# Encoder block: another way to the norms of q and k, and another order of the mixer stages

### Which function is being tuned?

```python
qkv = jax.nn.silu(centred_depthwise_conv(jnp.concatenate([q_a, k_a, v_a], axis=-1), conv_w))
q_a, k_a, v_a = jnp.split(qkv.astype(F32), [GDN_QK, 2 * GDN_QK], axis=-1)
...
q_a = l2norm(to_heads(q_a, GDN_DK)) * (GDN_DK ** -0.5)
k_a = l2norm(to_heads(k_a, GDN_DK))
...
o_fwd = gated_delta_chunked(q_a, k_a, v_a, g[0], beta[0])
o_bwd = flip(gated_delta_chunked(flip(q_a), flip(k_a), flip(v_a), flip(g[1]), flip(beta[1])))
...
def l2norm(t):
    return t * lax.rsqrt(jnp.sum(t * t, axis=-1, keepdims=True) + EPS)
```

### Which lines change?

The squares of q and k are now made by GpSimd ahead of the `norm` stage, from the channel-major tiles, and summed over the channels by TensorE against a column of ones; only k and v are transposed. TensorE waits in `norm` for GpSimd's two products. `sub1` and `sub2` wait for all that was issued before them on VectorE, ScalarE and GpSimd; before, they left the newest VectorE and GpSimd instruction out. The list of stages is built anew: `norm` and `gram` have no rest behind them, the first and the third batch may start one pair earlier, the attention scores of the next head come ahead of `pT` of this one, and the second q block is projected ahead of k and v. Two gate tiles and two expert buffers change places.

```diff
--- before.py
+++ after.py
@@ -58,7 +58,7 @@
 
 BLOCKS = [("q", OFF_Q, 0), ("k", OFF_K, 0), ("v", OFF_V, 0), ("z", OFF_Z, 0), ("z", OFF_Z + NB, 1),
           ("aq", OFF_AQ, 0), ("aq", OFF_AQ + NB, 1),
-          ("k", OFF_K + NB, 1), ("v", OFF_V + NB, 1), ("q", OFF_Q + NB, 1),
+          ("q", OFF_Q + NB, 1), ("k", OFF_K + NB, 1), ("v", OFF_V + NB, 1),
           ("ak", OFF_AK, 0), ("ak", OFF_AK + NB, 1), ("av", OFF_AV, 0), ("av", OFF_AV + NB, 1)]
 BLOCKS += [("ga", OFF_GA + NB * i, i) for i in range(4)] + [("gd", OFF_GD + NB * i, i) for i in range(4)]
 QKV_THERE = (3, 10)
@@ -70,7 +70,7 @@
 
 
 LEVELS = 6
-GDN = {"norm": (4, 3, 0), "decay": (4, 3, 1), "gram": (5, 0, 0), "first": (0, 1, 1)}
+GDN = {"norm": (3, 2, 2), "decay": (4, 3, 1), "gram": (5, 0, 0), "first": (0, 1, 1)}
 for _l in range(1, LEVELS):
     GDN[f"lt{_l}"] = (1, 1, 1) if _l <= 2 else (0, 1, 0)
     GDN[f"sub{_l}"] = (2, 0, 1) if _l < LEVELS - 1 else (1, 0, 0)
@@ -79,8 +79,7 @@
 ATT = {"score": (10, 4, 0), "pT": (0, 1, 0), "pv": (3, 0, 0)}
 ATT_END = {"norm": (2, 1, 0), "turn": (0, 1, 0)}
 GDN_BATCHES = HEADS // 2
-RESTS = [{"norm": 1, "gram": 1, "out": 2}] * 2 + [{"norm": 1, "out": 2}] * 2
-ATT_RESTS = {"norm": 3, "pv": 1}
+RESTS, ATT_RESTS = {"out": 2}, {"norm": 4}
 
 
 DIAG = 7
@@ -124,10 +123,9 @@
 
 ATT_STAGES = [((0, "score"), ATT["score"])]
 for _a in range(HEADS):
-    ATT_STAGES.append(((_a, "pT"), ATT["pT"]))
     if _a < HEADS - 1:
         ATT_STAGES.append(((_a + 1, "score"), ATT["score"]))
-    ATT_STAGES.append(((_a, "pv"), ATT["pv"]))
+    ATT_STAGES += [((_a, s), ATT[s]) for s in ("pT", "pv")]
 ATT_STAGES += [((HEADS, s), ops) for s, ops in ATT_END.items()]
 
 
@@ -143,21 +141,17 @@
             order.append(("pair", b, s))
             if conv:
                 order.append(conv.pop(0))
-            if gdn and (gdn[0][1] < 2 or b >= GDN_AGAIN):
-                todo = gdn if (b, s) >= (GDN_AGAIN if gdn[0][1] >= 2 else MIX_FROM, TAPS + 1) else None
+            if gdn and (gdn[0][1] < 2 or b >= GDN_AGAIN) and (b, s) >= (MIX_FROM, TAPS):
+                todo = gdn if b != GDN_AGAIN and gdn[0][1] < 2 or b > GDN_AGAIN or s >= TAPS else None
             else:
                 todo = att if b >= ATT_FROM and not gdn else None
             if rest:
                 rest -= 1
             elif todo:
-                stage = todo.pop(0)
-                order.append(stage)
-                if stage[0] == "gdn":
-                    rest = RESTS[stage[1]].get(stage[2], 0)
-                elif stage[1:] == (0, "score"):
-                    rest = 2
-                elif stage[1] == HEADS or stage[1] < HEADS - 1:
-                    rest = ATT_RESTS.get(stage[2], 0)
+                order.append(todo.pop(0))
+                rest = RESTS.get(order[-1][2], 0) if order[-1][1] < HEADS else ATT_RESTS.get(order[-1][2], 0)
+                if order[-1][0] == "att" and order[-1][2] == "score":
+                    rest = int(order[-1][1] < HEADS - 1)
         order.append(("end", b, 0))
         if BLOCKS[b][0] in CONV:
             conv = [("conv", b, k) for k in range(TAPS + 1)]
@@ -213,9 +207,8 @@
 
 
 PIECE = 2048
-GATES_APART = EXTRA
-EARLY_SLOTS = [8192, 10240, 20480, 22528, 0]
-MERGED_SLOTS = [EXTRA, 2048, 4096, 6144, 18432]
+EARLY_SLOTS = [8192, 10240, 20480, 22528, EXTRA]
+MERGED_SLOTS = [0, 2048, 4096, 6144, 18432]
 UNIT_SLOTS = [UNIT_RING + UNIT * i for i in range(3)]
 STAGE_SLOTS = [ROUNDED + R_STAGE + STAGE * i for i in (4, 0, 2)]
 PART_SLOTS = [H2 + 4096, H2 + 6144]
@@ -391,13 +384,13 @@
         def gate(br, k):
 
             n = 4 * br + k
-            return at((QKV + 1024, QKV, GATES_APART, GATES_APART + 1024, *range(2048, 6144, 1024))[n], 4 * T)
+            return at(QKV + 1024 * n if n < 2 else 1024 * (n - 2), 4 * T)
 
         ya, yd = at(YA, HEADS, T), at(YD, HEADS, T)
 
 
 
-        g_sq = at(G_KS, 2, 2 * T)
+        g_sq = at(G_KS, 2, 2, T)
         g_E, g_LT, g_AT, g_UT, g_T, g_TT, g_Z = (
             at(o, 2, 2, 2, CH) for o in (G_E, G_LT, G_AT, G_UT, G_T, G_TT, G_Z))
         g_EG, g_XV, g_XK, g_KS, g_U = (at(o, 2, 2, 2, P) for o in (G_EG, G_XV, G_XK, G_KS, G_U))
@@ -751,21 +744,22 @@
                 elif s == "first":
                     pe.wait_ge(gdn_sem["act"], gdn_count.value("act", (b, s)))
                     pe.wait_ge(gdn_sem["dve"], gdn_count.value("dve", (b, "gram"), 4))
-                elif s in ("sub1", "sub2"):
-                    pe.wait_ge(gdn_sem["act"], gdn_count.value("act", (b, s)))
-                    pe.wait_ge(gdn_sem["dve"], gdn_count.value("dve", (b, s), -1))
-                    pe.wait_ge(gdn_sem["pool"], gdn_count.value("pool", (b, s), -1))
                 else:
-                    wait_part(pe, gdn_sem, gdn_count, "pe", (b, s))
+                    wait_part(pe, gdn_sem, gdn_count, "pe", (b, s), {"pool": 2} if s == "norm" else {})
                 heads = (2 * b, 2 * b + 1)
                 single = dict(start=True, stop=True)
                 if s == "norm":
 
                     pe.wait_ge(block_out, QKV_THERE[b // 2])
-                    for k, src in enumerate((qT, kT, vT)):
+                    for k, src in enumerate((kT, vT)):
                         for h in range(2):
                             for t in range(2):
-                                last = turn(mix(k, 2 * h + t), src[:, heads[h] % 4, t * P:(t + 1) * P], ident)
+                                turn(mix(k, 2 * h + t), src[:, heads[h] % 4, t * P:(t + 1) * P], ident)
+                    for qk in range(2):
+                        for h in range(2):
+                            for t in range(2):
+                                n = qk * 4 + h * 2 + t
+                                last = mm(mix(2)[:, n:n + 1], g_sq[:, qk, h, t * P:(t + 1) * P], ones[:, 0:1], **single)
                 elif s == "decay":
 
                     if b == 0:
@@ -1224,12 +1218,9 @@
                     act.wait_ge(chunk_used, KC * (b + 1))
                     if kind == "ga" and i == 0:
 
-                        act.wait_ge(gdn_sem["pe"], gdn_count.value("pe", (GDN_BATCHES - 1, "norm"), 1))
-                    if kind == "ga" and i == 1:
-
                         act.wait_ge(gdn_sem["pe"], gdn_count.value("pe", (GDN_BATCHES - 1, "first")))
                         act.wait_ge(gdn_sem["pool"], gdn_count.value("pool", (GDN_BATCHES - 1, "lt3")))
-                    if kind == "gd" and i == 0:
+                    if kind == "ga" and i == 2:
 
                         for e in ("dve", "pool", "pe"):
                             act.wait_ge(gdn_sem[e], gdn_count.total[("dve", "act", "pool", "pe").index(e)])
@@ -1248,10 +1239,8 @@
             def gdn_stage(b, s, ahead):
                 act.wait_ge(gdn_sem["pe"], gdn_count.value("pe", (b, s), 1))
                 if s == "norm":
-                    gdn_line(act_(g_sq, banks[:, MIX:MIX + 2, :], ACT.Square))
-                    gdn_line(act_(g_v.rearrange("p a b c -> p (a b c)"), bank(MIX + 2), ACT.Copy))
-                    act.wait_ge(gdn_sem["dve"], gdn_count.value("dve", (b, s), 1))
-                    gdn_line(act_(rn, rn, ACT.Sqrt, bias=eps_c[:, 0:1]))
+                    gdn_line(act_(rn, bank(MIX + 2)[:, 0:8], ACT.Sqrt, bias=eps_c[:, 0:1]))
+                    gdn_line(act_(g_v.rearrange("p a b c -> p (a b c)"), bank(MIX + 1), ACT.Copy))
                 elif s == "decay":
                     gdn_line(act_(g_kT.rearrange("p a b -> p (a b)"), bank(MIX), ACT.Copy))
                     gdn_line(act_(flat(g_EG), m23, ACT.Exp))
@@ -1413,6 +1402,15 @@
 
             def gdn_stage(b, s):
                 here = slice(2 * (b % 2), 2 * (b % 2) + 2)
+                if s == "norm":
+
+                    pool.wait_ge(block_out, QKV_THERE[b // 2] - 1)
+                    for e in ("dve", "act", "pe"):
+                        if gdn_count.value(e, (b, s)):
+                            pool.wait_ge(gdn_sem[e], gdn_count.value(e, (b, s)))
+                    for i, m in enumerate((qT, kT)):
+                        gdn_line(tt_(g_sq[:, i], m[:, here, :], m[:, here, :], ALU.mult))
+                    return
                 if not GDN[s][2]:
                     return
                 pool.wait_ge(gdn_sem["pe"], gdn_count.value("pe", (b, s), 1))
@@ -1563,9 +1561,6 @@
                     dve.wait_ge(chunk_used, KC * (b + 1))
                     if conv_blocks(b) == 4:
 
-                        dve.wait_ge(gdn_sem["pe"], gdn_count.value("pe", (1, "norm"), 1))
-                    if conv_blocks(b) == 6:
-
                         dve.wait_ge(gdn_sem["pe"], gdn_count.value("pe", (1, "first")))
                         dve.wait_ge(gdn_sem["pool"], gdn_count.value("pool", (1, "lt3")))
                 tap = (2, 0, 1, 3, 4)[k]
@@ -1606,10 +1601,8 @@
                 dve.wait_ge(gdn_sem["pe"], gdn_count.value("pe", (b, s), 1))
                 if s == "norm":
                     dve.wait_ge(gdn_sem["act"], gdn_count.value("act", (b, s), 1))
```

(4 more changed lines are left out.)

### What does the profiler show before the change?

How to read it: one execution, slowest core, us unless ns; L and a number is a source line. 1 busy time by engine, 2 the same in 40 slices (tenths; PEclk the granted TensorE clock), 3 DMA queues, 4 the chain that set the end, 5 groups by cost and what they waited for, 6 DMA issues and landing times.

```text
span 1861.2 us, 28783 instructions
## 1 busy us (share of the span) xinstructions
PE 1792.5 (96%) x12183; PEld 1149.6 (62%) x12183; DVE 894.5 (48%) x1495; ACT 545.2 (29%) x899; POOL 71.2 (4%) x48
## 2 busy tenths in 40 slices
PE   7999999999999999999899999999999999999995
PEld 7989999987777787888644344443444433444342
DVE  6875576755656776675323233332333323323233
ACT  5653444534436675454211000000000000000003
POOL 0002020020200000100000000000000000000001
PEclk9999999999999999999999999999999999999998
DMA  6543333333333448675699999999999999999995
GB/s 242 182 160 126 124 118 125 123 115 134 116 127 123 160 158 296 230 286 190 226 422 421 421 421 421 421 421 421 420 421 421 421 421 421 421 420 422 421 421 243
DMA packets 127997, 539.80 MB, mean 290 GB/s; under 512 B 15601, under 2 KB 15867, under 8 KB 78075
## 3 DMA queue, kind: packets, MB, share of 16 engines
q1 hardware_dynamic: 127595, 537.92, 73.5%
q10 hardware_dynamic: 272, 0.01, 0.0%
HBM read 535.80 MB, written 2.10 MB: 289 GB/s over the span
## 4 chain that ended last, share of the span: by engine, by line
PE 44%; DMA 4%; DVE 2%; issue 0%; ACT 0%; SPq 0%; DVEq 0%; ACTq 0%
PE banks L1032 22%; PE banks L1056 11%; PE banks L1018 6%; DMA arena<-in_w_exp_up_dram 4%; PE banks L1073 4%; DVE arena L1904 1%; PE banks L1041 1%; PE banks L1004 0%; ACT arena L1399 0%; SPq L557 0%; DVE arena L1964 0%; DVEq L301 0%; DVE arena L1795 0%; DVE late L1876 0%; DVE arena L1940 0%
## 5 line engine op out<-in xcount | busy, mean ns | idle before, releaser
L666 PE MATMUL banks<-rounded 128*128 128x256 f32 (+1 forms) x1280 | 444.9, 348 | 6.2 <-DVE rounded L1496 6.2
L667 PE MATMUL banks<-rounded 128*128 128x256 f32 (+1 forms) x1280 | 431.5, 337 | 0.0
L668 PE MATMUL banks<-rounded 128*128 128x256 f32 (+1 forms) x1280 | 431.4, 337 | 0.0
L1496 DVE TENSOR_TENSOR rounded<-arena,rounded 128x512 fp32r<-128x512 f32 x480 | 327.6, 710 | 190.0 <-ACT rounded L1183 187.1
L1183 ACT ACTIVATE rounded<-arena 128x512 fp32r<-128x512 f32 x480 | 292.8, 629 | 357.8 <-PE banks L668 340.1
L1032 PE MATMUL banks<-arena 128*64 128x512 f32 x1392 | 367.3, 597 | 2.9 <-DMA arena<-in_w_exp_up_dram 2.8
L1904 DVE SCALAR_TENSOR_TENSOR arena<-banks,arena 128x512 f32<-128x512 f32 x248 | 186.0, 750 | 220.2 <-PE banks L1073 207.3
L666 PEld LDWEIGHTS banks<-rounded 128*128 128x128 f32 x1280 | 243.4, 190 | 41.5 <-issue 8.7
L668 PEld LDWEIGHTS banks<-rounded 128*128 128x128 f32 x1280 | 243.5, 190 | 26.0
L667 PEld LDWEIGHTS banks<-rounded 128*128 128x128 f32 x1280 | 243.8, 190 | 22.6
L1032 PEld LDWEIGHTS banks<-arena 128*64 128x64 f32 x1392 | 108.6, 137 | 182.9 <-issue 181.3
(11 more groups left out here) (273 smaller groups left out, 1170.3 us busy)
## 6 DMA issues: line engine op xcount, KB each, us to landing
arena<-in_w_exp_down_dram SPq DMA_DIRECT2D x90, 1024.0 KB, 26.4
arena<-in_w_in_dram SPq DMA_DIRECT2D x88, 1024.0 KB, 4.9
arena<-in_w_exp_gate_dram SPq DMA_DIRECT2D x87, 1024.0 KB, 26.0
arena<-in_w_exp_up_dram SPq DMA_DIRECT2D x87, 1024.0 KB, 25.5
upper<-in_w_exp_up_dram SPq DMA_DIRECT2D x41, 1024.0 KB, 25.0
upper<-in_w_exp_gate_dram SPq DMA_DIRECT2D x41, 1024.0 KB, 26.1
upper<-in_w_exp_down_dram SPq DMA_DIRECT2D x38, 1024.0 KB, 25.7
arena<-in_w_out_dram SPq DMA_DIRECT2D x16, 1024.0 KB, 5.4
```

The costliest lines, as they stand in the source:

```text
L666: mm(out, lh, rh, start=first, stop=False, skip_group_check=True)
L667: mm(out, lh, rl, start=False, stop=False, skip_group_check=True)
L668: return mm(out, ll, rh, start=False, stop=final, skip_group_check=True)
L1496: tt_(low, unit(m // 4)[:, m % 4, :], high.bitcast(F32), ALU.subtract).then_inc(split_l, 1)
```

### What were the times without the change?

| | before |
|---|---|
| median of three runs | 1862.95 us |
| profiled execution, own time | 1862.95 us |
| span of the profiled execution | 1861.2 us |
| PE busy | 1792.5 us, 96% |
| DVE busy | 894.5 us, 48% |
| ACT busy | 545.2 us, 29% |
| POOL busy | 71.2 us, 4% |
| PE idle before the stage `first`, for VectorE's products of `gram` (L742 for L1633) | 2.0 us in 2 waits, longest 1.2 |
| PE matmuls of the decay sums (128x128 weights, 8 columns, L691) | x16, 1.8 us |
| PE transposes of q, k and v (L768) | x48, 5.9 us |
| DMA share, 1100 to 1861 us | 0.99 |

### What was expected?

The prediction took TensorE to bound the changed stretch, busy 96% of the span. Its terms, 4.9 + 1.8 + 5.2 + 2.0 + 0.5 + 1.7 - 2.8, added 13.3 us, giving 1876 us, between 1869 and 1884.

### Faster or slower?

Change in run time: +1.3%.

The changed kernel takes 1889.63 us, the median of four runs (1884.59 to 1890.21), against 1862.58 us before; the ratio is 1.0134, 95% interval 1.0119 to 1.0147. It is 27 us slower. The profiled execution took 1888.64 us.

A forecast was written before the change was run, and what follows sets the result against it.

The forecast's parts named there:

- the column sums: In norm: TensorE drops 16 transposes of 0.12 us and gains 32 column sums of about 0.12, +1.7 us.
- The attention order: In attention: the later pT gives back up to 2.8 us of TensorE's waits, counted as -2.8.
- The SiLU of v: Norm of head pairs 0 and 2, one pair earlier, waits for this SiLU: 1.9 and 3.0 us, together 4.9.
- GpSimd's squares: Norm of pairs 1 and 3 waits for two GpSimd multiplies of 1.35 us behind a ScalarE copy: 1.8 us for both.
- sub1 and sub2: Both now wait for VectorE's product; taken as 1.3 us a head pair, 5.2 us in all.
- The missing rest behind gram: Without the rest behind gram, pairs 0 and 1 wait as the other two do: 2.0 us in all.
- The norm chain with its table load: In the delta rule's norm stage: this chain leaves a wait of 0.5 us.
- the delay would not be absorbed: Expert weights stream behind the buffers that the mixers free, so nothing absorbs the summed delay of 13.3 us.

### Why was the prediction wrong: the direction held, the size was half?

The forecast was 1876 us, 13.3 us slower, between 1869 and 1884. The kernel takes 1889.63 us, 27 us more than before. The forecast named the right place, TensorE waiting in the mixers. Three of its steps failed: it left out the clock (8.5 us) and the new wait of the attention (5.9 us), and it took the column sums at about a third of what they cost.

**The main cause.** TensorE bounds the input projection, and the change makes it idle more often and gives it more to do. In the profiled executions its waits in the mixers rose from 6.6 to 20.3 us (+13.7), its granted clock fell to 1.2 GHz four times where it had not fallen before (8.5 us lost), and the column sums cost 4.9 us more than the transposes that they replace. With about 2.1 us for 13 more stops (an estimate: the last matmul before one ran 0.39 us where the next would have started 0.23 us after it) that is 29.2 us. The projection does end nearly that much later: the first matmul of the branches behind it starts at 734.70 us, before at 706.09, which is 28.6 us. Later 3.0 us come back, 1.7 of it a wait for VectorE in the branch matmuls of the kernel before, and 25.6 us of span are left.

**The clock was not in the sum (8.5 us).** The page before shows a full clock throughout the mixers, and the forecast took it as given. The drops came behind the first three norms and the first pv. What one costs is seen on the same sixteen instructions: the column sums took 3.18 us where the clock fell and 1.84 where it was full. That the drops cost time was shown by filling the idle with matmuls on constants that nobody reads: with 15.6 us of such filler, less than the 20.3 us of waits, the kernel took 1880.43 us. It is 19.7 us above the kernel before and not 27.1; in its profiled execution waits and filler together are 23.0 us, and the clock lost 5.1 us less before 900 us and 1.7 less in the routing. With 31.0 us of filler the clock stood at 1.00 from 60 to 900 us, but that filler outlasted the waits, and the kernel took 1888.97 us. The Trainium skill, on the page TensorE: Matmul & The Clock Gate, section What's actually happening, says that "the default state is throttled, and activity releases the throttle". The rows agree in this: behind each drop to 0.50 TensorE stayed busy, and the clock came back to 1.00. What exactly brings a drop stays partly open. Waits can do it without column sums: with the old norm in the new order, drops stood behind waits of 2.5 and 3.2 us. Column sums can stand ahead of one with almost no idle: once, in the kernel with 15.6 us of filler, TensorE had been idle for 0.12 us. Most drops had both or a long wait ahead of them, and the same wait of 1.76 us with the same column sums brought one in the changed kernel's profile and none with the old order of attention. No run separates the shares.

**The attention order was misread (forecast -2.8, measured +3.1).** The forecast saw that pT waits 2.8 us before and would not after. That held. It did not follow ScalarE: with the next head's scores ahead of pT, ScalarE does four exponentials before it copies pT, behind a table load of 1.28 us in one case and a wait of 1.35 us for VectorE in another, and pv waits 5.9 us in all for the copy, 3.2 at the worst. With the old order of attention put back alone pv waited no more, and the kernel took 1883.84 us, 22.6 us above the kernel before and not 27.1, though the intervals of the two overlap.

**The column sums were mis-sized (forecast +1.7, measured +4.9).** The forecast took 32 instructions of 0.12 us. There are 64: each sum in float32 is two. The profile before had shown it: the kernel writes eight matmuls for the decay sums, and the row says x16 and 1.8 us. Sixteen instructions of the column sums hold TensorE for 1.71 us (482.00 to 483.71), which is 6.8 us for the four norms, less 2.0 for sixteen transposes. The Trainium skill, page TensorE: Matmul & The Clock Gate, section LDWEIGHTS (loading the stationary operand), gives a load of P columns of weights about P / 1.2 ns, 107 ns for 128 columns; sixteen make 1.7 us as an estimate, and the trace agrees with its 1.71. The new norm alone in the old kernel, with its third batch moved out of the way, took 1869.60 us, 8.3 us more than before, 6.1 in the lowest run; 1.7 us of waits of norm are in that.

**What held.** The SiLU of v: forecast 4.9 us, measured 3.2 more than before (1.76 twice, less 0.3; the table load that stood ahead of the third batch's SiLU was elsewhere). GpSimd's squares: 1.8 forecast, 1.2 measured, since two took 2.16 us and not 2.7. sub1 and sub2: 5.2 forecast, 4.0 measured, 3.1 for VectorE and 0.9 for GpSimd. The missing rest behind gram: 2.0 forecast, 2.1 measured. The norm chain with its table load: 0.5 forecast, none measured. These five make 10.5 us of the 14.4 that were forecast. They are read from the trace: the waits of sub1 and sub2 and the rest behind gram were not undone alone. That the delay would not be absorbed held too: from the routing to the end, the span is 962.0 us before and 961.1 after.

**Undoing one part was not shown to pay.** With the start moved back by one pair, 3.5 us of waits and 5.1 us of clock went, and the kernel still took 1886.89 us, 25.7 us above the kernel before: pv, `first` and others grew by 5.0 us, and the drop in the routing by 1.7. With the old norm put back it took 1885.08 us, 23.9 above the kernel before, and `decay` then waited 7.6 us for the longer norm chain. Both are within the spread of the changed kernel's own executions, so neither gain is shown; the waits that came in their place are.

### What carries over to other kernels?

When small stages are laid between the matmuls of a bound TensorE, follow every engine's list through the new order, not only the one that waits now: what an engine must do ahead of the operation that releases TensorE decides. Count instructions, not lines of code, for narrow float32 matmuls. And price new idle pieces above their length: here 13.7 us of new waits and 4.9 us of narrow matmuls came with 8.5 us of lost clock.

### What did the runs show of the hardware?

- The clock can fall behind short interruptions of a busy TensorE. The first pv waited 3.2 us and the two windows behind it had 0.63 and 0.52; behind the first norm, a wait of 1.76 us and then sixteen one-column matmuls, four windows of 2 us were at 0.69, 0.50, 0.50 and 0.60.
- Whether it falls varies. With the old norm in the new order, waits of 1.7 and 2.6 us at 112 and 119 us brought no drop, and a wait of 2.5 us at 369 us brought one. Executions of the changed kernel took from 1884.3 to 1890.4 us, those near 1884.5 with a mean clock of 0.989 to 0.991, those near 1889 with 0.987 or 0.988.
- A float32 matmul of 128 by 128 on float32 constants was two instructions and took 0.246 us of TensorE (31.0 us over 126 of them), and one of a single column took 0.214 (1.71 us over eight sums), hardly less.
